# A second K set made in the opening of a hybrid decoder block on eight cores, with weight loads and casts in later slots

## What was changed

The second K set (b = 1) is made between the u groups 13 and 14 instead of in slot 3, the third in slot 4 instead of 6. The products of C for the third are computed one slot earlier. The first two W_in blocks of the filler work load in slots 5 and 8 instead of 2 and 4, and the casts of W_o and W_glu start in slots 9 and 26 instead of 1 and 17. ScalarE takes the statistics of x tiles one u group ahead, and in a slot with a K set its copies stand ahead of the evacuations.

```diff
-PREP_C = {2: (2, 3)}
-PREP_PE = {3: 1, 6: 2}
+PREP_C = {2: (1, 2)}
+PREP_PE = {4: 2}
...
+                if b == 1:
+                    te.wait_ge(a_ks, 2)
...
-            ks = 2
             for n in range(11, 16):
                 u_group(n)
+                if n == 13:
+                    prep(1, 0)
+            ks = 4
...
+            x_stat(5)
+            x_evac(4)
             for n in range(11):
-                x_stat(5 + n)
-                x_evac(4 + n)
+                if n < 10:
+                    x_stat(6 + n)
+                x_evac(5 + n)
                 if n == 1:
                     constants_c()
                 u_evac(n)
                 if n == 8:
                     prep_k(0)
-            x_evac(15)
...
-            for i in range(14, 19):
+            u_evac(14)
+            prep_k(1)
+            for i in range(15, 19):
                 u_evac(i)
             for S in range(32):
+                if S in PREP_PE:
+                    prep_k(PREP_PE[S])
                 for i in HALF[2 * S]:
                     evac(i)
-                if S in PREP_PE:
-                    prep_k(PREP_PE[S])
...
-                if S == 2:
+                if S == 5:
                     load_h(0, 4, 16)
-                if S == 4:
+                if S == 8:
                     load_h(1, 5, 16)
...
-                if 1 <= S <= 16:
-                    cast_wo(S - 1)
-                if S in (17, 19, 21, 23):
-                    cast_glu((S - 17) // 2)
+                if 9 <= S <= 24:
+                    cast_wo(S - 9)
+                if S in (26, 27, 28, 29):
+                    cast_glu(S - 26)
...
             store_k(0)
+            store_k(1)
             for b8 in range(3):
                 load_u(b8)
```

## The computation

```python
D_MODEL, BATCH, SEQ, D_FF = 2048, 8, 2048, 5632
# 16 query heads and 4 key/value heads of 64; window 128; 64 SSM groups of 16 channels, 64 states
def reference(x, ...):                                       # one layer
    xn = rms_norm(x, g_pre_mix)
    q, k, v, u = split(xn @ w_in)                            # 1024, 256, 256, 1024 columns
    attn = sliding_window_attention(rotary(q), rotary(k), v, sinks)
    # S5: s[t] = lam * s[t-1] + Bbar u[t] (complex, per group), y = Re(C s) + d_skip * u
    z = gelu(s5_ssm(u, ...))
    ssm = z * sigmoid(z @ w_glu + b_glu)
    mix = concat[rms_norm(attn), rms_norm(ssm)] @ w_o
    h = x + rms_norm(mix, g_post_mix)
    hn = rms_norm(h, g_pre_ffn)
    ff = (silu(hn @ w_gate) * (hn @ w_up)) @ w_down
    return h + rms_norm(ff, g_post_ffn)
```

## The kernel as it stood

| | |
|---|---|
| timed runs of the kernel | 2626.75, 3027.84, 3047.72 us |
| profiled execution | 2635.28 us, span 2633.7 us on the slowest core |
| busy share of the span | TensorE 92%, VectorE 58%, ScalarE 31%, GpSimd 17% |
| chain that ended last, by engine | PE 76%, DVE 9%, issue 5%, DMA 5%, ACT 3% |
| chain, largest entries by line | PE L656 39%, L682 23%, L453 4%, L442 3%; DMA KT from Kst 1%; DMA xt from x 1% |
| 0 to 120 us: TensorE busy, mean clock by 40 us | 13.09, 26.51, 35.52 us; 1.00, 0.91, 0.96 |
| 160 to 200 us: TensorE busy, clock, DMA share | 17.79 of 40 us; 0.79; 0.91 |
| 200 to 240 us: the same | 33.42 of 40 us; 0.82; 0.39 |
| 240 to 400 us: TensorE and VectorE busy by 40 us | 34.51, 34.51, 29.76, 34.58 and 30.49, 31.38, 34.23, 28.97 us |
| last matmul group of W_in ends near | 514 us |

### Its profile

The page is one execution under the profiler, slowest core; times in us unless marked ns, Lnnn a source line. Parts: engine busy times, 40 slices in busy tenths (PEclk is TensorE's granted clock), DMA queues, the critical chain, the costliest instruction groups (busy, mean ns, idle before and its releaser), DMA issues.

```text
span 2633.7 us, 40871 instructions; the slowest of 8 cores (2607.1 to 2633.7 us)
## 1 busy us (share of the span) xinstructions
PE 2433.4 (92%) x12781; PEld 1201.1 (46%) x12992; DVE 1531.1 (58%) x2445; ACT 809.4 (31%) x1630; POOL 439.9 (17%) x630
## 2 busy tenths in 40 slices
PE   4867889886989989999999999999999999999998
PEld 2434668743444434444444444444444444444443
DVE  5555778465888678777777320007888877710003
ACT  5533433464666532222222000003222222200002
POOL 0133666531222100000000000000000000010002
PEclk9988989988999999999999999999999999999999
DMA  9674534553787966554545765537889744564447
GB/s 270 141 121 91 112 78 84 122 155 114 182 209 190 232 126 144 96 92 82 95 81 94 158 133 104 101 70 158 167 177 182 154 89 84 91 118 77 77 76 263
DMA packets 235007, 341.75 MB, mean 130 GB/s; under 512 B 163760, under 2 KB 172336, under 8 KB 213168
## 3 DMA queue, kind: packets, MB, share of 16 engines
q0 software_dynamic: 32400, 173.09, 37.5%
q1 hardware_dynamic: 202400, 166.05, 23.2%
HBM read 406.13 MB, written 63.96 MB: 178 GB/s over the span
## 4 chain that ended last, share of the span: by engine, by line
PE 76%; DVE 9%; issue 5%; DMA 5%; ACT 3%; SPq 1%; DVEq 0%; POOLq 0%; ACTq 0%; POOL 0%
PE ps L656 39%; PE ps L682 23%; PE ps L453 4%; PE ps L442 3%; PE ps L621 2%; PE ps L464 2%; PE ps L555 1%; DMA KT.72_114<-Kst.52_94 1%; DMA xt.30_72<-x 1%; DVE ast.25_67 L1047 1%; DMA hnT.152_194<-hn.151_193 1%; DVE hn.151_193 L1106 1%; DVE ast.24_66 L1047 1%; ACT hn.151_193 L1581 1%; DVE Ab.148_190 L1087 1%
## 5 line engine op out<-in xcount | busy, mean ns | idle before, releaser
L1214 DVE TENSOR_TENSOR hf.243_285<-ps,gpo.198_240 128x512 f32<-128x512 f32 x16 | 11.1, 692 | 249.9 <-ACT junk.153_195 L1629 236.6
L656 PE MATMUL ps<-hnT.152_194,wsm.159_201 128*128 128x512 bf16 x517 | 120.1, 379 | 1.2 <-DVE wsm.159_201 L1151 0.6
L656 PE MATMUL ps<-hnT.152_194,wsm.160_202 128*128 128x512 bf16 x518 | 120.5, 379 | 0.5
L656 PE MATMUL ps<-hnT.152_194,wsm.162_204 128*128 128x512 bf16 x517 | 120.2, 379 | 0.6
L656 PE MATMUL ps<-hnT.152_194,wsm.161_203 128*128 128x512 bf16 x518 | 120.3, 379 | 0.5
L1629 ACT ACTIVATE ps<-ps 128x512 f32<-128x512 f32 x32 | 18.6, 582 | 293.5 <-DVE ev.184_226 L1207 142.3
L1151 DVE TENSOR_TENSOR wsm.162_204<-raw.158_200 128x1024 bf16<-128x1024 bf16 x110 | 74.7, 682 | 47.6 <-PE ps L682 47.6
L1629 ACT ACTIVATE junk.153_195<-ps 128x512 bf16<-128x512 f32 x16 | 9.6, 597 | 255.7 <-PE ps L682 255.7
L656 PEld LDWEIGHTS ps<-hnT.152_194,wsm.159_201 128*128 128x128 bf16 x528 | 51.4, 98 | 63.3 <-issue 1.7
L656 PEld LDWEIGHTS ps<-hnT.152_194,wsm.160_202 128*128 128x128 bf16 x528 | 51.7, 98 | 62.3
L656 PEld LDWEIGHTS ps<-hnT.152_194,wsm.162_204 128*128 128x128 bf16 x528 | 51.7, 98 | 62.3
(11 more groups left out here) (1453 smaller groups left out, 6084.0 us busy)
## 6 DMA issues: line engine op xcount, KB each, us to landing
raw.155_197<-w_gate POOLq DMA_DIRECT2D x22, 1024.0 KB, 8.1
raw.156_198<-w_up POOLq DMA_DIRECT2D x22, 1024.0 KB, 8.0
raw.158_200<-w_gate POOLq DMA_DIRECT2D x22, 1024.0 KB, 9.0
raw.157_199<-w_up POOLq DMA_DIRECT2D x22, 1024.0 KB, 9.2
woscr<-w_o POOLq DMA_DIRECT2D x16, 512.0 KB, 7.3
xr.146_188<-x SPq DMA_DIRECT2D x8, 1024.0 KB, 6.0
xr.147_189<-x SPq DMA_DIRECT2D x8, 1024.0 KB, 6.1
hscr<-xr.146_188 SPq DMA_DIRECT2D x8, 1024.0 KB, 4.9
```

The lines of the kernel that those rows point to most:

```text
L656: mi = mm(ps[:, (2 + p) % 8, :], lhsT=lhs[:, c, :], rhs=rhs[:, c, :], start=(c == 0), stop=(c == 7))
```

## A guess before measuring

TensorE was taken to bound this stretch. From 2627 to 2635 us, 20 + 4 + 8 + 5 - 3 = 34 us, of which VectorE takes perhaps 4 back: 30 us less, 2600 us, range 2580 to 2619.

## Timing with the edit

| | before | after |
|---|---|---|
| undisturbed timed executions | 2625.94 to 2630.47 us | 2611.60 to 2615.91 us |
| profiled execution | 2635.28 us, span 2633.7 | 2613.16 us, span 2611.6 |
| busy share of TensorE, VectorE, ScalarE | 92%, 58%, 31% | 94%, 59%, 31% |
| last matmul of the x turns, mean of 8 cores | 109.0 us | 104.3 us |
| first matmul on u in the SSM, mean | 133.1 us | 133.4 us |

The means are over the eight cores of the profiled execution. The end of the slots is the start of the first matmul behind the last slot's filler work; the last `ssm_out` ends 3.3 us later.

The account below looks back on a forecast made before the run.

Parts of the forecast that it names:

- TensorE's wait for the second K set to land: First SSM slots: the set, stored from about 126 us, lands in time, so the whole 20.3 us wait goes: 20 us.
- the low clock behind it: Behind that wait, about ten microseconds of matmuls ran at the low clock, 4.82 us per 15 instead of 3.40: 4 us back.
- The eight stores ahead of the first u load in SyncE's queue: End of the opening: the stores push the u load from 121.34 to about 132; the SSM's first matmul waits 3 us.
- The statistics one group ahead in the opening: Opening: the lead removes perhaps a third of twelve TensorE waits of 1.4 us each for normalised x tiles: 5 us.
- ScalarE's K copies ahead of the evacuations: Slots with a K set: most of seven TensorE waits for the copies, 14.3 us in all, disappears: 8 us.
- The late casts holding up transposes: Rotary slots: moved loads and casts delay transposes and later K sets, a 20 us stall; with the late u load, about 2640 us.
- VectorE takes 4 us back: Slots after the opening: VectorE, busy for three quarters of them, takes perhaps 4 us of the summed gain back.

Follow-up runs that it names:

- the first four experiments: Changed kernel with one thing different each: loads and casts back, K sets back, u loads before the second set's stores, copies back; ratios to before 0.9913, 0.9928, 0.9917, 0.9962.

## Review

### Why the prediction was wrong in size

**What made the kernel faster.** The main cause is not the early K set but ScalarE's order of work: its copies of a K set ahead of the slot's evacuations, with the x statistics one group ahead. With these two parts alone the kernel took 0.9922 of the time before (interval 0.9903 to 0.9941), the whole change 0.9946 (0.9928 to 0.9963), and the 32 SSM slots ended at 421.8 us against 421.1 (441.4 before; means of eight cores). Of the 19.6 us that these two parts gain by the end of the slots, 4.1 lie before slot 0, where of the two only the lead of the statistics can act, and 15.6 in the slots, where the copies stand. With only the copies put back behind the evacuations, and the rest of the change kept, the slots ended at 430.5 us. The early set with the later loads and casts removes a true wait and pays it back. Against the kernel with ScalarE's two parts alone, slots 0 to 8 are 12.2 us shorter (69.6 against 81.8 us), but slot 0 starts 6.1 us later, slots 20 to 24 take 4.8 us more, and slots 8 to 20 0.7 us. That leaves under 1 us.

The prediction was 2600 us, 30 us less; the undisturbed executions took 2611.6 to 2615.9 us, 14 us less. Its direction was right and its size twice too large. The direction was in part luck: the early K set, on which 24 of the 34 us rested, on balance adds nothing once its own costs are paid, and the two ScalarE parts, put at 13 us together, give the whole measured gain by themselves. Step by step:

- **TensorE's wait for the second K set to land, 20 us and 4 for the low clock behind it: mis-sized, the step that failed.** It was read on the slowest core of one execution. On the eight cores TensorE waited 20.3, 19.8, 15.4, 11.8, 6.2, 0.5 and twice 0 us for it, and the longest waits make a core the slowest. From slot 4 to 8, where this wait lies, the mean core took 52.5 us before and 41.2 after, clock included: 11.3 us instead of 24. Part of that is another wait of the same kind, which the prediction did not name: three cores waited 9.3 to 17.1 us for the third set's stores to leave the buffer that ScalarE fills. The 4 us were 3 by their own working (ten microseconds at 4.82 instead of 3.40). That the set would land in time was right.
- **The eight stores ahead of the first u load in SyncE's queue, 3 us lost: mis-sized.** With the u loads put ahead of these stores, slot 0 starts 6.0 us earlier and the slots end 6.0 us earlier. The 3 us counted only the delay against the start before; but the opening had become 4.7 us shorter and the u load would have come earlier with it. The stores took that gain whole: the first matmul on u started at 133.1 us before and 133.4 after.
- **The statistics one group ahead in the opening, 5 us: right.** The last x turn ended 4.7 us earlier, and 4.1 us earlier in the kernel with ScalarE's two parts alone. The lead was not undone alone. It reached the slots only in the kernels without stores ahead of the u load.
- **ScalarE's K copies ahead of the evacuations, 8 us: about right, and too low where nothing hides it.** Put back alone, they cost 9.4 us at the end of the slots, though only about 4 us in the timed executions (ratio 0.9962 against 0.9946, intervals that overlap). The kernel with only copies and statistics changed gains 15.6 us over the one before from slot 0 on (slots 0 to 4: 32.0 to 29.7; 4 to 8: 52.5 to 52.1; 8 to 20: 107.8 to 99.4; 20 to 24: 41.8 to 37.3). Part of the saving in slots 20 to 24 is lost again by the late casts.
- **The late casts holding up transposes: told as the way to the other side, at 20 us, and not in the sum.** On the slowest core a train of eight K stores held SyncE for 11.1 us instead of 5.4, the rotary transpose behind it came late, and VectorE and TensorE waited. It costs 4.4 us on the mean core (slots 20 to 24: 42.1 against 37.7 with loads and casts early), not 20. With the casts alone early these slots took 37.3 us, so it is the casts. It falls unevenly, from 38.4 to 46.1 us by core, and the kernel's time is that of the slowest core.
- **VectorE takes 4 us back: not separated.** No run here isolates it.

Added up on the mean core, the trace shows 20.3 us less at the end of the slots, not 30; the timed executions show 14. The rest lies mostly in the base: the profiled execution before took 2635.28 us, 5 to 9 us more than its undisturbed timed ones. Its cores took 2623.4 us on the mean, where seven other undisturbed executions of the kernel before, timed with the first four experiments, have means of 2616.6 to 2622.8 us. Which core stalled in those, and for how long, is not on record: that this difference comes from the K wait is likely but not shown.

The waits for K stores and the one in slots 20 to 24 have one shape: small transfers of SyncE beside large ones of GpSimd. In the kernel before, the 4 KB store of the first K set landed after 1.8 us in quiet queues and that of the second after 29.7 us beside the loads and casts; with these moved to later slots and the second set still late, all its stores had landed 6 to 8 us after the first was issued. The Trainium skill, "DMA: Bandwidth & Descriptors", section "Queues, rings and completion order", says that each DMA engine takes turns between its queue rows and drains a whole packet of one before it switches; by that rule a small store can wait for a packet of a load or cast on each engine that it uses. The trace agrees in direction, with 29.7 us against 1.8; no run here separates this from other causes.

### What to carry to other kernels

A wait on the slowest core of one execution is the largest sample, not the mean: read it on every core before it enters a sum. A wait for an engine's copy can be a wait for a DMA one step further back: look at what that engine itself waited for. When a transfer is moved earlier or later in a queue that issues in order, look at what stands behind it, and at which small transfers the moved traffic will now run beside: here 12 us of wait were traded for 12 us elsewhere. A few short instructions at the head of a slot, ahead of work that ends with the slot anyway, were worth more at the end of the slots than the large wait.

### What the runs showed of the hardware

- SyncE's issue of a small DMA is not of fixed cost. In the changed kernel eight stores took 5.1 to 5.2 us to issue near 97 us, before the casts, and near 310 us, beside casts, 9.2 to 14.5 us on six of the cores; one store alone held SyncE for 5.9 us on the slowest core and for 9.5 us on another.
- The same program differs by core in the length of one DMA wait by some 20 us (0 to 20.3 us for the second K set in the kernel before; 4.3 to 22.4 us in the kernel with K sets, loads and casts put back), while stretches without such a wait agree within 0.1 us (slots 24 to the end: 70.0 us on all cores).
